# Ten single-row modulation steps from TensorE to VectorE, a new order of banks, and a tenth expert slot, in a three-layer diffusion block on one core

### What is the reference?

```python
# first block: no context output is needed, so the gate uses one row (c) alone
mod = silu_c @ w_ada[i] + b_ada[i]
shift, scale, gate = jnp.split(mod, 3, axis=-1)
mod_c = silu_cc @ w_ada[i] + b_ada[i]
...
x = x + gate[:, None] * (x_mix @ w_out[i])
x = rmsnorm(x, final_norm_w)

for l in range(2):
    need_ctx = l < 1
    mods = jnp.split(silu_c @ ada_w[l] + ada_b[l], 6, axis=-1)
    sh1, sc1, g1, sh2, sc2, g2 = [m[:, None, :] for m in mods]
    sh1c, sc1c, g1c, sh2c, sc2c, g2c = jnp.split(silu_cc @ ada_w[l] + ada_b[l], 6, axis=-1)
    h = rms_norm(x, norm_mix[l]) * (1.0 + sc1) + sh1
    ...                                  # even: attention; odd: attention and retention
    x = x + g1 * y
    h2 = rms_norm(x, norm_ffn[l]) * (1.0 + sc2) + sh2
    x = x + g2 * expert_choice_ffn(h2, moe_router[l], moe_w1[l], moe_w3[l], moe_w2[l])
    ...                                  # the context rows too where need_ctx
return rms_norm(x, final_norm)

def expert_choice_ffn(h, w_router, w1, w3, w2):        # 16 experts, 1024 wide
    aff = jax.nn.softmax((h @ w_router).astype(jnp.float32), axis=-1)
    gate, idx = lax.top_k(jnp.swapaxes(aff, 1, 2), cap)
    xe = h[bidx, idx]
    hid = silu(einsum('becd,edf->becf', xe, w1)) * einsum('becd,edf->becf', xe, w3)
    ye = einsum('becf,efd->becd', hid, w2) * gate[..., None]
    return jnp.zeros_like(h).at[bidx, idx].add(ye)
```

### What does the change do?

Steps 4, 5 and 22 to 29, of which only the row of `c` is needed, leave TensorE: VectorE forms the product with the one row, slab by slab, into one of two 128x512 accumulators (`ada_part`), and TensorE sums that over the partitions (`ada_sum`). The chunk order and the ring slots around them are written out. A bank is now opened by age of its last closing. A tenth slot of layer 1's experts lies over the gates, so the experts' small tiles move for layer 1, and the final gain is loaded at the end. The one-hot of the first expert is formed ahead of the others, layer 0's first half of an expert's input is signalled by itself, and retention's norm goes by query tile.

```diff
-ADA_GROUPS = [range(0, 4), range(4, 18), range(18, 30)]
+ADA_GROUPS = [range(0, 4), range(6, 18), range(18, 22)]
+VEC_STEPS = [4, 5, *range(22, 30)]
...
+        RING_AT = {"w_out0": 0, "w_out1": 1, "ada0.4": 2, "ada0.5": 2, "w_out2": 0, "ada2.4": 2, "w_out3": 1, "ada2.5": 2, "even0": 0, "even1": 2, "ada2.6": 1,
+                   "even2": 0, "even3": 2, "ada2.7": 1, "ada2.8": 1, "even4": 0, "ada2.9": 1, "ada2.10": 1, "ada2.11": 1, "even5": 2,
+                   "even_out1": 1, "even_out0": 0}
...
-        N_SLOTS = 10
+        N_SLOTS = 11
...
-        moe_slots.append([turn % 3, 3, 4, 5, 6, 8, (turn + 1) % 3, (turn + 2) % 3, 7])
+        moe_slots.append([turn % 3, 3, 4, 5, 6, 8, (turn + 1) % 3, (turn + 2) % 3, 10, 7])
...
+            def oldest(self):
+                return min((b for b in range(8) if b not in self.open_banks), key=lambda b: self.last[b].no if self.last[b] else b - 8)
             def open(self, name, by):
-                while self.next % 8 in self.open_banks:
-                    self.next += 1
-                b = self.next % 8
-                self.next += 1
+                b = self.oldest()
...
         for h in range(HEADS):
-            if h % 4 != 3:
+            if h % 3 != 2:
                 ADA_AT_HEAD[h] = 6 + len(ADA_AT_HEAD)
...
+            def ada_sum(k):
+                kind, v, half = ada_kind(k)
+                n = VEC_STEPS.index(k)
+                pe.wait_ge(vec_step, n + 1)
+                t = B.open(f"col{k}", "dve")
+                if kind == "col":
+                    for j in range(4):
+                        last = mm(t.ps[:, 2 * j:2 * j + 2], ada_acc[n % 2][:, P * j:P * j + P], ones[:, 0:2], True, True)
+                elif kind == "ffn":
+                    ...
+                else:
+                    last = mm(t.ps[:, :], ones, ada_acc[n % 2], True, True)
+                B.close(t, last)
...
             done_with("zf")
-            ada_rows(4)
-            ada_rows(5)
...
             ada_cols(1)
-            for k in (4, 5):
-                ada_gate(k)
-            for k in range(ADA_LEFT, 26):
-                ada_rows(k)
...
                         norm_half(2, 1)
-                        ada_rows(27)
+                        ada_sum(22)
                     if i == 1:
-                        ada_rows(26)
+                        for k in (4, 5):
+                            ada_sum(k)
...
-            ada_rows(28)
...
             norm_half(2, 0)
-            ada_rows(29)
+            ada_sum(23)
...
             ada_cols(2)
-            for k in (22, 23, 28, 29):
-                ada_gate(k)
+            ada_sum(24)
+            SUM_AT = {"nq0": 25, "nq1": 26, "nq2": 27, "nk0": 28, "nk1": 29}
...
-                warm(5)
+                warm(4)
...
+                        if l == 0 and i == 0 and half == 0:
+                            pe.wait_ge(x_half, e + 1)
+                        elif i == 0:
+                            wait_took(pe, f"x{l}.{e}")
...
+            def ada_part(k):
+                s, i = ADA[k]
+                n = VEC_STEPS.index(k)
+                name, acc = f"ada{s}.{i}", ada_acc[n % 2]
+                if n >= 2:
+                    dve.wait_ge(mm_done, tiles[f"col{VEC_STEPS[n - 2]}"].no)
+                if k in ROW_STEPS:
+                    V.tensor_scalar(acc, ada_bias, ident[:, ROW_STEPS.index(k):ROW_STEPS.index(k) + 1], None, ALU.mult)
+                dve.wait_ge(filled[place[name]], 16 * fill_no[name])
+                w = chunk_view(name)
+                for kt in range(KT):
+                    c = silu_c[min(s, 1)][:, kt, 30:31]
+                    if kt == 0 and k not in ROW_STEPS:
+                        last = V.tensor_scalar(acc, w[:, kt, :], c, None, ALU.mult)
+                    else:
+                        settle()
+                        last = V.scalar_tensor_tensor(out=acc, in0=w[:, kt, :], scalar=c, in1=acc, op0=ALU.mult, op1=ALU.add)
+                last.then_inc(vec_step, 1)
+                chunk_freed[name] = (vec_step, n + 1)
...
+            ada_part(22)
             norm_half(2, 1)
+            ada_gate(22)
+            ada_part(23)
             residual("o1_", 2, lambda j: gate_1, 1)
             norm_rows(2)
             norm_half(2, 0)
+            ada_gate(23)
...
+            ada_part(24)
+            ada_part(25)
             ada_cols(2)
-            for k in (22, 23, 28, 29):
+            for k in (24, 25, 26, 27):
+                ada_taken(k)
+                ada_part(k + 2)
+            for k in (28, 29):
                 ada_gate(k)
...
+                first = ps[:, 0:EXPERTS * T].rearrange("p (a b) -> p a b", b=EXPERTS)[:, :, 0:1]
+                V.tensor_tensor(d_e[0][:, 0:T, :], C("iota").unsqueeze(1).to_broadcast([P, T, CAP]), first.to_broadcast([P, T, CAP]), ALU.is_equal).then_inc(d_ready, 1)
...
+            RET_AT = {1: (0, 0), 2: (0, 1), 3: (1, 0), 4: (1, 1), 7: (3, 0), 8: (3, 1), 9: (4, 0), 10: (4, 1)}
...
+                    elif i < len(moe_slots[l]) and s == 10:
+                        sp.wait_ge(res_done, 16)
...
             load_experts(1)
+            sem_, v = chunk_freed[LAST_FIRST]
+            sp.wait_ge(sem_, v)
+            sp.dma_start(gain_2, A["final_norm_2"].unsqueeze(0).to_broadcast([P, D])).then_inc(arena_in["gain2"], 16)
```

More of the change, by code:

```diff
@@ L205, in build @@
         norm_a = fixed.take(5, 16)
+        GATE_1 = fixed.at
         gate_1 = fixed.take(D)
@@ L231, in build @@
         chunk("w_four", "w_fourier", 0, 512)
-        for i in range(4, 6):
-            chunk(f"ada0.{i}", "w_ada", i, 512)
         for i in range(5):
@@ L237, in build @@
             chunk(f"zs{i}", "w_in", 2 + i, 512)
-        for i in range(20):
+        for i in range(16):
             chunk(f"ada{i // 12 + 1}.{i % 12}", f"ada_w{i // 12}", i % 12, 512)
[L240 to L251, removed]
+        RING_AT = {"w_out0": 0, "w_out1": 1, "ada0.4": 2, "ada0.5": 2, "w_out2": 0, "ada2.4": 2, "w_out3": 1, "ada2.5": 2, "even0": 0, "even1": 2, "ada2.6": 1,
+                   "even2": 0, "even3": 2, "ada2.7": 1, "ada2.8": 1, "even4": 0, "ada2.9": 1, "ada2.10": 1, "ada2.11": 1, "even5": 2,
+                   "even_out1": 1, "even_out0": 0}
+        for name in RING_AT:
+            i = int(name[-1])
+            if name[:3] == "ada":
+                s, i = int(name[3]), int(name[5:])
+                chunk(name, ["w_ada", "", "ada_w1"][s], i, 512)
+            elif name[:5] == "w_out":
+                chunk(name, "w_out", i, D)
+            elif name[:8] == "even_out":
+                chunk(name, "even_w_out", i, D)
+            else:
+                chunk(name, "even_w_in", i, 512)
         N_PRE0 = len(chunks)
@@ L273, in build @@
                 continue
-            put(name, (turn + {"even0": 1, "ada2.11": -1}.get(name, 0)) % 3)
+            if name in RING_AT:
+                put(name, (turn + RING_AT[name]) % 3)
+                continue
+            put(name, turn % 3)
             turn += 1
+        turn += 2
         PIECES = 6 * EXPERTS
@@ L284, in build @@
             turn += 1
-        moe_slots.append([turn % 3, 3, 4, 5, 6, 8, (turn + 1) % 3, (turn + 2) % 3, 7])
+        moe_slots.append([turn % 3, 3, 4, 5, 6, 8, (turn + 1) % 3, (turn + 2) % 3, 10, 7])
         for i in range(PIECES):
-            put(f"m1.{i}", moe_slots[1][i % 9])
-        SLOT_AT = [RING0 + SLOT * i for i in range(6)] + [ARENA1, HT, XRES + 2048, ARENA2 + 1280]
+            put(f"m1.{i}", moe_slots[1][i % 10])
+        SLOT_AT = [RING0 + SLOT * i for i in range(6)] + [ARENA1, HT, XRES + 2048, ARENA2 + 1280, GATE_1]
+        LAST_FIRST = f"m1.{PIECES - 6}"
+        gain_2 = mem[:, SLOT_AT[place[LAST_FIRST]]:SLOT_AT[place[LAST_FIRST]] + D]
         def slot(s, k, n):
@@ L352, in __init__ @@
             def __init__(self, pe):
-                self.pe, self.count, self.next = pe, 0, 0
+                self.pe, self.count = pe, 0
                 self.ordinal = {"dve": 0, "act": 0, "turn": 0}
@@ L371, in scratch @@
             def scratch(self):
-                while self.next % 8 in self.open_banks:
-                    self.next += 1
-                prev = self.last[self.next % 8]
+                b = self.oldest()
+                prev = self.last[b]
                 if prev is not None:
                     self.pe.wait_ge(took_sem[prev.by], prev.ordinal)
-                return bank[self.next % 8][:, :]
+                return bank[b][:, :]
             def close(self, t, ins):
@@ L504, in build @@
         attT = Region(5 * SLOT, SLOT).take(KT, TOK)
+        ada_row2 = Region(ARENA2 + 3584, 512).take(512)
+        ada_acc = [Region(ARENA2 + 2560 + 512 * i, 512).take(512) for i in range(2)]
+        ones = tri_b[:, 1, 0:P]
         UNITS = [unit for u in range(16) for unit in (("d", u), ("n", 2 * u), ("n", 2 * u + 1))]
@@ L513, in build @@
         r = Region(GATE_MIX0, 2 * D)
-        hid, hidT, silu_h, dgT = r.take(512), r.take(512), r.take(512), r.take(2, SEQ)
```

(85 more changed lines are left out.)

1 line of the change is left out of this document (removed).

### Where does the old version spend its time?

How to read it: one execution, slowest core, us unless ns; L and a number is a source line. 1 busy time by engine, 2 the same in 40 slices (tenths; PEclk the granted TensorE clock), 3 DMA queues, 4 the chain that set the end, 5 groups by cost and what they waited for, 6 DMA issues and landing times.

```text
span 1925.3 us, 23376 instructions
## 1 busy us (share of the span) xinstructions
PE 1659.6 (86%) x9836; PEld 842.0 (44%) x9836; DVE 602.9 (31%) x1352; ACT 345.0 (18%) x847; POOL 50.3 (3%) x51
## 2 busy tenths in 40 slices
PE   6999998999999899899999989899998665666665
PEld 3744674446444564433333323265554332232322
DVE  1267839712100772321323113150553110110202
ACT  2222136412000671100000000020441000000000
POOL 1000200000010000000000000000000000000000
PEclk9999999999999899999999999999999888887878
DMA  9512239955231103499999999940337999999996
GB/s 369 199 64 88 88 134 416 423 211 220 88 113 52 44 1 131 177 418 428 426 428 428 428 427 428 425 194 28 131 138 325 428 426 426 428 427 427 427 428 293
DMA packets 39387, 538.16 MB, mean 280 GB/s; under 512 B 4362, under 2 KB 4618, under 8 KB 6644
## 3 DMA queue, kind: packets, MB, share of 16 engines
q1 hardware_dynamic: 38148, 530.80, 66.2%
q0 software_dynamic: 1136, 5.88, 0.8%
HBM read 535.61 MB, written 1.05 MB: 279 GB/s over the span
## 4 chain that ended last, share of the span: by engine, by line
PE 61%; DMA 31%; DVE 4%; ACT 2%; issue 1%; DVEq 1%; POOL 0%; SPq 0%; POOLq 0%; ACTq 0%
PE bank L623 57%; DMA mem<-in_moe 26%; PE bank L633 3%; DMA mem<-in_ada_w 3%; DMA mem<-in_w_ada 1%; ACT mem L2296 1%; DVEq L1522 1%; PE bank L630 1%; DVE mem L1525 1%; DMA mem<-in_w_out 1%; DVE mem L2046 0%; DVE mem L2146 0%; POOL mem L2639 0%; DVE mem L1874 0%; DVE mem L2153 0%
## 5 line engine op out<-in xcount | busy, mean ns | idle before, releaser
L623 PE MATMUL bank<-mem 128*32 128x256 f32 (+11 forms) x9052 | 1546.1, 489 | 235.8 <-DMA mem<-in_moe 165.9
L623 PEld LDWEIGHTS bank<-mem 128*32 128x32 f32 (+2 forms) x9052 | 753.7, 147 | 957.2 <-issue 660.8
L2296 ACT ACTIVATE mem<-bank 128x512 f32<-128x512 f32 (+5 forms) x270 | 133.5, 504 | 1112.2 <-PE bank L623 715.1
L2046 DVE TENSOR_TENSOR mem<-mem,bank 128x512 f32<-128x512 f32 (+1 forms) x32 | 17.8, 556 | 493.6 <-PE bank L623 493.6
L633 PE MATMUL bank<-mem 128*128 128x128 f32 x752 | 123.8, 292 | 21.6 <-DVE mem L2046 4.5
L633 PEld LDWEIGHTS bank<-mem 128*128 128x128 f32 x752 | 86.4, 147 | 106.4 <-issue 57.6
L2065 DVE TENSOR_TENSOR mem<-bank,mem 32x512 f32<-32x512 f32 (+1 forms) x120 | 66.6, 555 | 206.4 <-PE bank L623 205.2
L1683 DVE SCALAR_TENSOR_TENSOR mem<-mem 128x256 f32<-128x256 f32 x160 | 86.9, 543 | 10.4 <-issue 0.9
L1525 DVE TENSOR_SCALAR mem<-bank,mem 128x128 f32<-128x128 f32 (+2 forms) x124 | 40.1, 392 | 39.2 <-PE bank L633 39.0
L2639 POOL TENSOR_TENSOR mem<-mem 128x1 f32<-128x1 f32 (+5 forms) x20 | 16.1, 804 | 1367.0 <-DVE mem L1525 1367.0
L2241 ACT ACTIVATE mem<-bank 128x256 f32<-128x256 f32 (+2 forms) x46 | 16.7, 399 | 129.5 <-PE bank L623 129.5
(11 more groups left out here) (200 smaller groups left out, 523.7 us busy)
## 6 DMA issues: line engine op xcount, KB each, us to landing
mem<-in_moe SPq DMA_DIRECT2D x190, 2048.0 KB, 34.9
mem<-in_ada_w SPq DMA_DIRECT2D x24, 2048.0 KB, 11.5
mem<-in_w_in SPq DMA_DIRECT2D x10, 2048.0 KB, 8.3
mem<-in_w_ada SPq DMA_DIRECT2D x6, 2048.0 KB, 12.8
mem<-in_even_w_in SPq DMA_DIRECT2D x6, 2048.0 KB, 7.7
mem<-in_w_out SPq DMA_DIRECT2D x4, 2048.0 KB, 9.0
mem<-in_odd_w_in SPq DMA_DIRECT2D x3, 2048.0 KB, 19.8
mem<-in_even_w_out SPq DMA_DIRECT2D x2, 2048.0 KB, 7.5
```

The source lines that it names most:

```text
L623: return nc.tensor.matmul(o, lhsT, rhs, start=start, stop=stop, skip_group_check=True)
L2296: took(name, S.activation(o, i, func))
```

### How fast was the old version?

| | |
|---|---|
| time, median of 3 runs | 1923.8 us (1923.5 to 1927.45) |
| the profiled execution's own time | 1927.36 us |
| its span in the profile | 1925.3 us |
| granted TensorE clock, mean | 0.948 |
| TensorE busy | 1659.6 us (86%) |
| VectorE busy | 602.9 us (31%) |
| ScalarE busy | 345.0 us (18%) |
| DMA | 538.16 MB, mean 280 GB/s |
| chain that ended last | PE 61%, DMA 31%, DVE 4%, ACT 2% |

### What was predicted before the run?

TensorE was taken to bound the kernel to about 630 us, except DMA and nearly VectorE in the heads, then DMA in the experts. Savings of 13.7 + 18 + 10 + 5 + 3, about 50 us, gave 1874 us, range 1861 to 1889.

### Did it help?

New time over old: 0.990, so faster.

The changed kernel takes 1908.11 us (median of 4 runs, 1904.49 to 1908.87) against 1925.62 us for the kernel before on the same chip (median of 4): ratio 0.990, 95% interval 0.988 to 0.9921, some 18 us less. The forecast was 1874 us, 1861 to 1889. It came out faster, as forecast, but by 18 us and not by 50.

What follows compares the result with a forecast made beforehand.

Steps and rivals of the forecast that it cites:

- the part that the forecast put at 42 us: Ten modulation steps leaving TensorE: 13.7 us from steps 4 and 5, 18 around the heads, 10 from steps 26 to 29.
- the step that failed first: A modulation step has the columns of 16 matmuls of 128x256, so it costs TensorE 6.87 us.
- the stretch that steps 4 and 5 left: Gapless TensorE stretch in which steps 4 and 5 stood; their leaving was to save 13.7 us.
- The heads: Scan's heads: four chunks fewer ahead of the first output weights, 5.0 us each, 20 in all, 18 after VectorE's load.
- The forecast's caveat: In the heads, VectorE's own load may hold back some of the 20 us, leaving 18.
- Steps 26 to 29: Gapless TensorE stretch: 27.5 us taken out, less waits of 6 us each, lost norm cover and sums; about 10 left.
- The sums over the partitions: TensorE's sums of VectorE's products, said to add 2 us against the saving of steps 26 to 29.
- the norm's lost cover: The norm ahead of the even layer loses the work that covered it, costing 3 us.
- The tenth slot: Layer 1's experts: one more piece prefetched ahead of a DMA-bound stage at 412 GB/s, 5 us.
- Banks, first experts, retention's norm: The first experts' chain, the banks and retention's norm bring perhaps 3 us together.
- The bound: DMA bounds both expert stages, which start when the work ahead is done, so savings ahead reach the end.
- its losing case: VectorE at 1.09 us an operation and one shared slot starve projections; heads don't shorten; near 1930 us; slower: chance 0.03.

### Why was the prediction wrong?

**The main cause.** The change brought 18 us where 50 were forecast, because the part that the forecast put at 42 us, ten modulation steps moved from TensorE to VectorE, brought 2 to 4 us: with that part alone undone the kernel took 1910.44 us against 1908.11 us. Against that kernel the changed one won 16.5 us ahead of the even layer and lost 12.2 us in it. The gain was small because a step had cost TensorE 2 us and not 6.9, and the loss is a wait for loads. Steps 24 to 29 pass one ring slot, a buffer for one chunk, so each load (7.5 to 8.6 us from the wait's start to its end) stands behind the product before it (6.5 us), some 14 us a step, while TensorE has 7.8 us of projection and sum from one step to the next. With the five loads left out and the products kept, the stretch from the even layer's norm to its attention took 164.00 us and not 177, TensorE without a gap, and the time fell to 1894.92 us.

**What a step costs TensorE: the step that failed first.** The prediction priced a step by its columns, at the 6.87 us that 16 full-width records take. A step's stationary side is only 32 columns wide, and its eight matmuls write to four different quarters of the partitions. With steps 26 to 29 done twice in the kernel before, they added 8.2 us, 2.05 us each, and 1.7 us each where the granted clock was 1.00. The trace before had it plainly, in TensorE's timeline, a step in the heads and a part of the output projection (start us, us, engine line op, idle before):

```profile
301.34 1.92 PE L623 MATMUL bank<-mem 128*32 128x512 f32 x16 [1.48 <-DMA mem<-in_ada_w]
...
416.67 13.90 PE L623 MATMUL bank<-mem 128*128 128x512 f32 x32
```

Sixteen records of 128x512 in 1.92 us can't have gone one after another: the output projection's 32 records of that width and full tiles take 13.90 us, so 16 of them some 6.9 us. The Trainium skill, "TensorEngine Tiling (Array Packing)", section Tiling Modes, says that with 128 rows and 32 columns the array is four independent tiles that can work in parallel; the 1.92 us agree with that. No run put narrow matmuls all into one quarter, so that the four quarters make the difference, and not the narrow side by itself, isn't shown by itself. So the stretch that steps 4 and 5 left gave 3.8 us at the same granted clock, not 13.7, and the output projection 4.1 us, of which the modulation part made 2.4.

**The heads: 18 us forecast, 13.0 measured, for a mostly wrong reason.** The forecast counted four chunks less ahead of the first output weights at 5.0 us each. With four loads left out of the kernel before, the output projection started 4.3 us earlier. The heads proper gained 3.0 us, and VectorE is what paces them in the changed kernel (busy 46.82 of 48.00 us, and the one that TensorE waits for most there); 10.0 us came from behind them, where steps 24 and 25, their two loads and the gates of 4 and 5 no longer stand between the heads and the output projection. The forecast's caveat, that VectorE's load in the heads may hold some back, was right and was given too little weight: 2 us of 20.

**Steps 26 to 29: +10 us forecast, a loss of about 9 us measured** (4.1 us won up to the norm, 13.0 us lost behind it). The mechanism, a load and a product in turn in one slot at some 14 us a step, was right, and the idle time came out below its forecast: 12 to 18 us in two or three waits, 8.4 us in two measured. The forecast's own terms, 27.5 less 12 to 18, less 3 and 2, give 4.5 to 10.5 us, and it took the upper end. Four things were wrong. What the waits were set against was 27.5 us and in truth 8. The wait's second price was missed: after 5.8 us idle TensorE ran at the lower clock for about 8 us, and its busy time grew by 4.6 us. The sums over the partitions were put at 2 us and cost more: with the loads left out, TensorE's stretch was no shorter than before (164.0 against 163.5 us), though two steps and four gates had left it. And the norm's lost cover, 3 us, cost nothing: TensorE had no wait from 364 to 443 us, where that norm is formed.

**The tenth slot: 5 us forecast, 3.1 us by the traces.** With nine slots again the changed kernel took 1910.76 us (ratio to the kernel before 0.9916, against 0.990), and the two intervals overlap, so by the times alone zero isn't excluded. **Banks, first experts, retention's norm: 3 us forecast, far too little.** With everything but the modulation part in place the kernel is 0.82% faster than before, some 16 us: by its trace 6.6 us in layer 1's router and experts (the slot's 3 among them), 4.1 in layer 0's router and first expert, 1.7 in the odd layer, and 0.6 to 2.3 in each of the four stages up to the attention, which weren't taken apart further. Two of these are less than they look: of the first stage's 2.3 us, 1.7 are a higher granted clock in that execution, and the kernel before with four loads left out took 116.92 us for the router's stage, where the kernel before took 118.45 us, so 1.5 of the 4.1 us came without any of these parts. With banks in rotation again the changed kernel's time rose by 6 us by the medians (4.5 us by the trace behind the first stage). What the first experts' chain and retention's norm bring was not measured alone.

**The bound held.** The prediction had DMA bound both expert stages, so that what is saved ahead of them reaches the end. It did: layer 0's experts took 449.69 us before and 449.83 us after.

### What carries over to other kernels?

Price a matmul group by its own duration in the trace, never by its columns: here eight matmuls with a narrow stationary side, spread over four quarters of the partitions, took 2.05 us where their columns said 6.87, a factor of 3.4 on the largest term. When work moves to an idle engine, count the buffer's round trip (load, use, free, load) against the rate at which the other engine asks; one slot shared by six steps cost 13 us, and two would be the thing to try. Four small changes, of which the order of banks and the tenth slot were tried alone, added up to more than the headline: some 16 us against 2 to 4.

### What did the runs show of the hardware?

A wait of 5.8 us on TensorE cost some 10 us: the granted clock was 1.00 before the wait, fell within it, and was 0.50 from about 548 to 555 us; behind a wait of 2.5 us in the same stretch it stayed at 1.00. The Trainium skill, "TensorE: Matmul & The Clock Gate", section Part 1, gives 1.2 GHz as the idle and 2.4 GHz as the busy state; the 0.50 and 1.00 agree. With the wait gone the whole stretch of 164 us ran at 1.00.

A chained multiply-add of 128x512 float32 on VectorE, both tensors in on-chip memory, takes 752 ns, where one of 128x256 in the kernel before took 543 ns on average: half the elements save 209 ns only. The forecast's 0.8 us an operation was right; the 1.09 us of its losing case, twice the 543 ns, was 1.4 times too much.
